# A two-layer decoder trunk: the router matrix stored as adjacent head and rest with wide rows, router and turn done by halves, the first expert's rests placed elsewhere, the expert loop written out

**Trace summary.** The page is one execution under the profiler, slowest core; times in us unless marked ns, Lnnn a source line. Parts: engine busy times, 40 slices in busy tenths (PEclk is TensorE's granted clock), DMA queues, the critical chain, the costliest instruction groups (busy, mean ns, idle before and its releaser), DMA issues.

```text
span 1638.1 us, 20583 instructions
## 1 busy us (share of the span) xinstructions
PE 1601.2 (98%) x7637; PEld 1331.7 (81%) x7638; DVE 1292.3 (79%) x1298; ACT 1024.6 (63%) x947; POOL 55.9 (3%) x54
## 2 busy tenths in 40 slices
PE   8999999999999999999999999999999999999996
PEld 7888788888788788878888888888887888888885
DVE  6794675445697566888989888989888989888887
ACT  4655543443465643776777776777776777777773
POOL 0000000000000001000000200000200000200000
PEclk9999999999999998999999999999999999999998
DMA  9543366555453355899999998999998999999992
GB/s 313 182 146 116 105 217 206 192 187 187 134 172 129 103 181 189 308 357 323 364 376 366 367 373 310 369 375 365 357 375 317 370 375 364 369 372 335 364 371 88
DMA packets 230696, 453.23 MB, mean 277 GB/s; under 512 B 9920, under 2 KB 15552, under 8 KB 230592
## 3 DMA queue, kind: packets, MB, share of 16 engines
q1 hardware_dynamic: 228400, 447.60, 77.4%
q10 hardware_dynamic: 2192, 4.23, 0.7%
HBM read 450.75 MB, written 1.05 MB: 276 GB/s over the span
## 4 chain that ended last, share of the span: by engine, by line
PE 89%; DVE 7%; ACT 2%; issue 1%; DMA 0%; DVEq 0%; SPq 0%; ACTq 0%
PE bank L1515 27%; PE bank L1517 27%; PE bank L1516 27%; PE bank L1990 3%; DVE split L424 2%; PE bank L1685 1%; ACT split L418 1%; DVE split L440 1%; PE bank L1905 1%; ACT split L435 1%; PE bank L1876 0%; PE bank L1877 0%; PE bank L1714 0%; PE bank L1713 0%; DMA raw<-w_in_dram 0%
## 5 line engine op out<-in xcount | busy, mean ns | idle before, releaser
L440 DVE TENSOR_TENSOR split<-raw,split 128x2048 fp32r<-128x2048 f32 x327 | 747.4, 2289 | 110.7 <-ACT split L435 106.6
L435 ACT CAST split<-raw 128x2048 fp32r<-128x2048 f32 x327 | 625.6, 1914 | 188.8 <-PE bank L1517 188.8
L1515 PE MATMUL bank<-split,xe_pair 128*128 128x512 f32 x784 | 310.3, 396 | 3.8 <-DVE split L440 2.2
L1517 PE MATMUL bank<-split,xe_pair 128*128 128x512 f32 x784 | 305.9, 390 | 0.0
L1516 PE MATMUL bank<-split,xe_pair 128*128 128x512 f32 x784 | 305.3, 389 | 0.0
L424 DVE TENSOR_TENSOR split<-raw,split 128x2048 fp32r<-128x2048 f32 (+3 forms) x96 | 208.2, 2175 | 111.3 <-ACT split L418 111.0
L418 ACT CAST split<-raw 128x2048 fp32r<-128x2048 f32 (+3 forms) x96 | 174.3, 1818 | 169.2 <-PE bank L1517 169.2
L1515 PE MATMUL bank<-split,xT 128*128 128x512 f32 (+2 forms) x544 | 218.5, 402 | 4.5 <-DVE split L424 2.4
L1516 PE MATMUL bank<-split,xT 128*128 128x512 f32 (+2 forms) x544 | 209.3, 385 | 0.0
L1517 PE MATMUL bank<-split,xT 128*128 128x512 f32 (+2 forms) x544 | 209.2, 385 | 0.0
L1515 PE MATMUL bank<-split,hT 128*128 128x512 f32 x488 | 190.7, 391 | 0.0
(11 more groups left out here) (246 smaller groups left out, 1620.3 us busy)
## 6 DMA issues: line engine op xcount, KB each, us to landing
raw<-moe_w_dram SPq DMA_DIRECT2D x330, 1024.0 KB, 6.1
raw<-w_in_dram SPq DMA_DIRECT2D x31, 1024.0 KB, 5.1
raw<-dense_w_dram SPq DMA_DIRECT2D x30, 1024.0 KB, 5.0
raw<-w_out_dram SPq DMA_DIRECT2D x8, 1024.0 KB, 5.1
early<-moe_w_dram SPq DMA_DIRECT2D x6, 1024.0 KB, 12.6
raw<-w_o_mla_dram SPq DMA_DIRECT2D x4, 1024.0 KB, 5.1
raw<-w_o_dsa_dram SPq DMA_DIRECT2D x4, 1024.0 KB, 5.2
raw<-w_in_dram SPq DMA_DIRECT2D x4, 912.0 KB, 5.3
```

The source lines that it names most:

```text
L435: act.copy(split[:, n % SPLIT, HEAD, :], landing(n, j)[:, :]).then_inc(heads_made, 1)
L440: dve.tensor_tensor(split[:, n % SPLIT, REST, :], landing(n, j)[:, :], split[:, n % SPLIT, HEAD, :].bitcast(F32), ALU.subtract).then_inc(r ...
L1515: pe.matmul(out_, act_[REST], w[HEAD], start=first, stop=False)
L1517: return pe.matmul(out_, act_[HEAD], w[REST], start=False, stop=last)
```

**Old kernel.**

| | before |
|---|---|
| median of 3 runs | 1639.26 us (1639.09 to 1640.32) |
| time of the profiled execution | 1640.06 us |
| its span in the trace | 1638.1 us |
| TensorE products, busy | 1601.2 us, 98% of the span |
| VectorE, busy | 1292.3 us, 79% |
| ScalarE, busy | 1024.6 us, 63% |
| share of the chain that ended last: PE, DVE, ACT | 89%, 7%, 2% |
| HBM read | 450.75 MB, 276 GB/s over the span |

**Reference program.**

```python
def swiglu(x, w1, w3, w2):
    return (jax.nn.silu(x @ w1) * (x @ w3)) @ w2

def moe_ffn(x, w_router, w1, w3, w2):       # w_router: 1024 x 8; w1, w3: 8 x 1024 x 3584; w2: 8 x 3584 x 1024
    t = x.reshape(B * S, D)
    logits = (t @ w_router).astype(jnp.float32)
    top_val, top_idx = lax.top_k(logits, TOP_K)
    top_w = jax.nn.softmax(top_val, axis=-1)
    comb = jnp.sum(jax.nn.one_hot(top_idx, N_EXPERTS, dtype=jnp.float32) * top_w[..., None], axis=1)
    y = jnp.zeros_like(t)
    for e in range(N_EXPERTS):
        y = y + comb[:, e:e + 1] * swiglu(t, w1[e], w3[e], w2[e])
    return y.reshape(B, S, D)

for l in range(DEPTH):
    h = mixer_sublayer(x, ...)
    x = layer_norm(ALPHA * x + h, ln1_g[l], ln1_b[l])
    f = swiglu(x, ...) if l % 2 == 0 else moe_ffn(x, ...)
    x = layer_norm(ALPHA * x + f, ln2_g[l], ln2_b[l])
```

**Modification.**

- The router's head and rest lie side by side for each block of 128 rows (8 columns of head, 8 of rest), with zeros behind the last, and one product reads a row of 160 columns: the 16 of its own block, and 144 that nobody reads. Two products a block take the place of three. The sums with the head and with the rest come out in two groups of 8 columns, and VectorE copies both out of the bank and adds them; all that follows reads the copy.
- The router's products of a tile begin with the first half of its turned blocks; the turn of the second tile waits for each half of the norm by itself, with warmers between. The numbers of warmers change.
- The rest of the first expert unit is no longer made ahead of the router's choice, but behind the one-hots; the rests of the gathered tokens and of the second and third unit follow it, ahead of the expert weights. The first expert's products wait for the rests of the gathered first half, and those of the second unit for the second half.
- The loop over experts 1 to 6 is written out on all engines: each job stands in the program by itself, with constants in the place of registers.

```diff
--- before.py
+++ after.py
@@ -82,6 +82,7 @@
 FLOOR = -3.2e38
 SCATTER = ((2, 3), (4, 5))
 FIRST_JOB = (0, 0)
+ROUTER_W = 160
 PAIR_BANKS = (7, 2, 3, 7)
 CREDIT = 1
 
@@ -237,13 +238,13 @@
         before = put("before", [P, P], r_km + 4096)
         ones = put("ones", [P, P], r_km + 4608)
         wr = put("wr", [P, KD * EXPERTS], r_km + 5120)
-        wrs = put("wrs", [P, 2, KD * EXPERTS], r_km + 5376, F32R)
         small = put("small", [P, 192], r_vm)
         rt = small[:, 0:160].rearrange("p (t n) -> p t n", t=T)
         r_list, r_top, r_keys = rt[:, :, 0:16], rt[:, :, 16:24], rt[:, :, 24:32]
         r_exp, r_comb, r_pos = (rt[:, :, 40 + 8 * i:48 + 8 * i] for i in range(3))
         r_one = rt[:, :, 72:76]
-        sel = put("sel", [P, T, EXPERTS], r_vm + 1024, F32R)
+        sel = put("sel", [P, T, EXPERTS], r_vm + 768, F32R)
+        wrs = put("wrs", [P, KD * 2 * EXPERTS + ROUTER_W], r_vm + 832, F32R)
         counters = put("counters", [P, 2, P], r_vm + 2048, F32R)
         cur = small[:, 160:164]
         pair_pos = small[:, 164:168]
@@ -458,9 +459,8 @@
         def all_jobs(eng, job):
 
             job(FIRST_JOB, "first")
-            with eng.Fori(1, EXPERTS - 1, 2) as j:
-                job((j, 0), "odd")
-                job((j, 1), "even")
+            for j in range(1, EXPERTS - 1):
+                job((j, 0), "odd" if j % 2 else "even")
             job((EXPERTS - 1, 0), "last")
             return crowded_experts(eng, lambda j, e: job(j, "extra"))
 
@@ -532,10 +532,8 @@
                     sp.dma_start(as_weights(landing(n, j), 4, W), src).then_inc(done, 16)
 
             expert_stream(FIRST_JOB, 0)
-            with sp.Fori(1, EXPERTS - 1, 2) as e:
+            for e in range(1, EXPERTS):
                 expert_stream((e, 0), e)
-                expert_stream((e, 1), e + 1)
-            expert_stream((EXPERTS - 1, 0), EXPERTS - 1)
 
             crowded_experts(sp, expert_stream)
             for t in range(T):
@@ -589,12 +587,11 @@
                 weights_of(j, e)
 
             pair_picks(FIRST_JOB, 1)
-            with pool.Fori(1, EXPERTS - 1, 2) as e:
+            for e in range(1, EXPERTS):
                 weights_of((e, 0), e)
-                weights_of((e, 1), e + 1)
-                pool.wait_ge(comb_tr, nth(1, (e, 1), 1 + CREDIT))
-                pair_picks((e, 1), e + 2)
-            weights_of((EXPERTS - 1, 0), EXPERTS - 1)
+                if e % 2 == 0:
+                    pool.wait_ge(comb_tr, nth(1, (e, 0), 1 + CREDIT))
+                    pair_picks((e, 0), e + 1)
             crowded_experts(pool, extra_pick)
 
         @block.gpsimd
@@ -651,6 +648,10 @@
 
             return b[:, 0:k * P].rearrange("p (k s) -> p k s", k=k)
 
+        def router_part(part):
+
+            return wrs[:, 0:KD * 2 * EXPERTS].rearrange("p (k i e) -> p k i e", k=KD, i=2)[:, :, part, :]
+
         def hT_of(g):
 
             return hT_odd if g % 2 else hT
@@ -693,7 +694,7 @@
             act.wait_ge(slot_ids, 4)
             act.dma_start(wr[:, :].rearrange("p (k e) -> p k e", k=KD), a["moe_router"][0].rearrange("(k p) e -> p k e", p=P)).then_inc(router_in, 16)
             act.wait_ge(router_in, 16)
-            act.copy(wrs[:, HEAD, :], wr[:, :]).then_inc(wr_ready, 1)
+            act.copy(router_part(HEAD), wr[:, :].rearrange("p (k e) -> p k e", k=KD)).then_inc(wr_ready, 1)
 
         def act_experts(act):
             act.wait_ge(exp_in, 1)
@@ -1002,9 +1003,14 @@
             layer_norm(1, x, w2_half, 2)
 
         def dve_experts(dve, step):
+
+            def gathered_rest(j, kind, h):
+                dve.wait_ge(gat_ev, own_gathered(j, kind, h))
+                rest_of(dve, [xeT[:, i, 4 * h:4 * h + 4, :] for i in (HEAD, REST)], blocks(bank[6 + h], 4), gat_rest)
+
             dve.wait_ge(slot_ids, 4)
 
-            lg = bank[6][:, 0:T * EXPERTS].rearrange("p (t e) -> p t e", t=T)
+            lg_head, lg_rest = (bank[6][:, :].rearrange("p (t n) -> p t n", t=T)[:, :, i * EXPERTS:(i + 1) * EXPERTS] for i in range(2))
             for i, ones_and in enumerate((before, ones)):
                 dve.tensor_copy(counters[:, i, :], ones_and[:, :]).then_inc(slot_ids, 1)
             r_sel = sel[:, :, :].bitcast(F32)
@@ -1012,16 +1018,20 @@
             dve.memset(pos_of[:, :, EXPERTS:], 0.0)
             step(dve.memset(flags[:, :], 0.0))
             dve.wait_ge(route_mm, 1)
+            dve.tensor_copy(r_list[:, :, 0:EXPERTS], lg_head)
+            step(dve.tensor_copy(r_exp, lg_rest))
+            step(dve.tensor_tensor(r_exp, r_exp, r_list[:, :, 0:EXPERTS], ALU.add))
+            dve.tensor_copy(r_list[:, :, 0:EXPERTS], r_exp)
             for t in range(T):
-                dve.max(r_top[:, t, :], lg[:, t, :])
-            step(dve.tensor_copy(r_list[:, :, 0:EXPERTS], lg))
+                ins = dve.max(r_top[:, t, :], r_exp[:, t, :])
+            step(ins)
             step(dve.tensor_copy(r_keys[:, :, 0:2], r_top[:, :, 0:2]))
             for t in range(T):
                 ins = dve.match_replace(out=r_list[:, t, :], in_to_replace=r_keys[:, t, :], in_values=r_list[:, t, :],
                                         imm_value=TAKEN)
             step(ins)
             dve.tensor_scalar(sel[:, :, :], r_list[:, :, 0:EXPERTS], TAKEN * 0.5, None, ALU.is_lt).then_inc(chosen, 1)
-            dve.tensor_tensor(r_exp, lg, r_top[:, :, 0:1].to_broadcast([P, T, EXPERTS]), ALU.subtract).then_inc(exp_in, 1)
+            dve.tensor_tensor(r_exp, r_exp, r_top[:, :, 0:1].to_broadcast([P, T, EXPERTS]), ALU.subtract).then_inc(exp_in, 1)
 
             dve.wait_ge(pos_mm, 1)
             pos = bank[5][:, 0:T * EXPERTS].rearrange("p (t e) -> p t e", t=T)
@@ -1029,6 +1039,11 @@
             for t in range(T):
                 ins = dve.tensor_scalar(pick[:, t, :], slot_no[:, 0:CAP], r_pos[:, t, 0:1], None, ALU.is_equal)
             ins.then_inc(pick_put, 1)
+            make_rest(dve, FIRST)
+            gathered_rest(FIRST_JOB, "first", 0)
+            make_rest(dve, FIRST + 1)
+            gathered_rest(FIRST_JOB, "first", 1)
+            make_rest(dve, FIRST + SPLIT - 1)
 
             E = EXPERTS
             dve.wait_ge(pos_mm, 2)
@@ -1042,8 +1057,6 @@
             dve.tensor_tensor(r_comb, r_exp, r_one[:, :, 2:3].to_broadcast([P, T, EXPERTS]), ALU.mult).then_inc(placed, 1)
             dve.wait_ge(placed, 1)
             dve.tensor_copy(cur[:, 2:4], r_comb[:, :, 0:1].rearrange("p t n -> p (t n)")).then_inc(comb_put, 1)
-            make_rest(dve, FIRST + 1)
-            make_rest(dve, FIRST + SPLIT - 1)
 
             for src, dst, by in ((over, s1, 1), (s1, s2, 2), (s2, s4, 4)):
                 step(dve.tensor_tensor(dst[:, E:2 * E], src[:, E:2 * E], src[:, E - by:2 * E - by], ALU.add))
@@ -1085,10 +1098,9 @@
                         job_rest(dve, j, m)
                         if scatters_ahead:
                             expert_out_rest(job_ahead(j), m)
-                if kind in OWN_GATHER:
+                if kind == "extra":
                     for h in range(2):
-                        dve.wait_ge(gat_ev, own_gathered(j, kind, h))
-                        rest_of(dve, [xeT[:, i, 4 * h:4 * h + 4, :] for i in (HEAD, REST)], blocks(bank[6 + h], 4), gat_rest)
+                        gathered_rest(j, kind, h)
                 if kind != "first":
                     job_rest(dve, j, 2)
 
@@ -1501,9 +1513,10 @@
                     make_rest(dve, LAYER + SPLIT - 1)
                 else:
                     dve.wait_ge(wr_ready, 1)
-                    dve.tensor_tensor(wrs[:, REST, :], wr[:, :], wrs[:, HEAD, :].bitcast(F32), ALU.subtract).then_inc(wr_ready, 1)
+                    dve.memset(wrs[:, KD * 2 * EXPERTS:].bitcast(F32), 0.0)
+                    dve.tensor_tensor(router_part(REST), wr[:, :].rearrange("p (k e) -> p k e", k=KD), router_part(HEAD).bitcast(F32),
+                                      ALU.subtract).then_inc(wr_ready, 1)
                     layer_norm(2, x, out_half, 3)
-                    rest(26 + SPLIT)
                     dve_experts(dve, step)
                     layer_norm(3, y, None)
 
@@ -1834,27 +1847,27 @@
                     if (kind, g, half, t) == ("w1", 1, 0, T - 1):
                         turn(0)
 
-        def pe_experts(pe, tp, turn_x, x_split):
-
-            w = [wrs[:, i, :].rearrange("p (k e) -> p k e", k=KD) for i in (HEAD, REST)]
+        def pe_experts(pe, tp, turn_x_half, x_split):
+
             for t in range(T):
-                keep_warm(pe, 4, 3 if t else 7)
+                keep_warm(pe, 4, 3 if t else 9)
                 if t:
-                    turn_x(3, t)
-                    keep_warm(pe, 4, 4)
-                x_split(3, t, 0)
-                x_split(3, t, 1)
+                    for h in range(2):
+                        turn_x_half(t, h)
+                        keep_warm(pe, 4, 4 * h + 1)
                 if t == 0:
                     pe.wait_ge(wr_ready, 2)
-                out_ = bank[6][:, t * EXPERTS:(t + 1) * EXPERTS]
```

(21 more changed lines are left out.)

**Estimate beforehand.** The prediction took the router as bound by TensorE waiting on a chain of small steps, the expert loop by TensorE itself. Router 5.4 us and loop 3.5 us gave 8.9 us less, 1630.4 us, 8 in 10 between 1626.5 and 1634.5.

**Effect.** The edit saved 0.8% of the run time.

| | before | changed |
|---|---|---|
| median, same session | 1639.17 us (4 runs, 1639.07 to 1640.32) | 1625.77 us (4 runs, 1625.09 to 1627.76) |
| ratio to before | | 0.992, 95% interval 0.9908 to 0.9932 |
| time of the profiled execution, span | 1640.06, 1638.1 us | 1625.77, 1624.1 us |
| TensorE products, busy | 1601.2 us | 1591.0 us |

The account below looks back on a forecast made before the run.

Parts of the forecast that it names:

- Second tile's router earlier by 4.5 us: Router: second tile's products start about 2.5 us earlier by halves; 16 wide products instead of 24 save about 2 more.
- The choice longer by 0.6 us: Router's choice: two copies and an addition were expected to cost about 0.6 us.
- The gather faster by half of 2.4 us: Gather after the choice: 6.03 us at half clock, about 3.6 at full; half of the 2.4 counted, 1.2 us.
- The wait behind the gather, 1.8 us: Between gather and first expert product: TensorE's wait of about 1.9 us for VectorE's rests nearly goes, 1.8 us saved.
- 1.5 us given back in the first job: First expert: VectorE makes later rests while it runs, so the fourth unit's rest comes late, about 1.5 us lost.
- Loop written out, 3.5 us: Expert loop: waits at its entry and two back edges go when written out, some 3.5 us saved.
- Written-out code late beside the weight stream: Expert loop, slower case: two stalls of 1.6 us in each of six jobs cost 19 us, about 1650; slower 0.03.

**Why the prediction was wrong: the clock was counted by half.**

The time fell from 1639.17 to 1625.77 us, ratio 0.992 (0.9908 to 0.9932); 1630.4 us was forecast, with 8 in 10 between 1626.5 and 1634.5. The direction was right, and the time lies 0.7 us below the range.

**The main cause of the outcome.** The router stretch, from the last product of the second layer's mixer to the first expert product, shrank from 25.47 to 16.07 us, and the expert jobs' loop by 4.1 us or more. Another trace of the old router, of a kernel in which only the loop had been written out, had 23.80 us, so 1.7 of the 9.4 us hang on the execution. In the router two things carry the gain, as the changed kernel shows with one of them taken back:

- With three products of 8 columns a block in the place of two, the stretch took 21.65 us, 5.6 more, and the kernel 1631.52 us. The granted clock fell to the lower of its levels, 1.2 GHz, behind each tile's 24 products (0.62 as the mean of the stretch behind the first tile). The 16 more products at 0.11 us each are 1.8 us of the 5.6 at most. With two products, of 16 or of 160 columns, it stays at 1.00 through the gather, in the kernel before too when only its matrix was changed. Whether the count or the width of 8 columns matters was not separated.
- With VectorE's rests in their old order the stretch took 21.40 us, 5.3 more, the first job 1.4 less, and the kernel 1629.74 us. About 1.0 of the 5.3 us is the clock again, which fell during that kernel's gather (mean of 0.78), behind a wait of TensorE of 1.4 us for the choice.

The two overlap, since together they are more than the 9.4 us. The halves add 1.0 us: with each tile turned and split as a whole the stretch took 17.03 us.

**Step by step.**

- *Second tile's router earlier by 4.5 us.* It ends 8.95 us after the mixer's last product, before 13.85: 4.9 us. Right in size, but two of its reasons were wrong. The earlier start had been put down to working by halves; they bring 1.0 of its 3.3 us, as the run with whole tiles shows, and the other 2.4 came in the kernel before with nothing but its matrix changed. The wide rows, named as what may hold the clock, don't: with rows of 16 columns the stretch took 16.01 us at a clock of 1.00. Two products a block in the place of three do it. The stretch ahead of the second tile's products in the kernel before had a mean clock of 0.67, and 1.00 with the new matrix alone:

```profile
624.37:629.05 4.68, 4.08 (x23) 3.92 (x23) 1.52 (x3) 1.75 (x3) 0.00 (x0) 0.67 0.09 13
```

```profile
621.70:625.00 3.30, 2.55 (x23) 2.38 (x23) 2.19 (x5) 1.81 (x3) 0.00 (x0) 1.00 0.16 46
```

- *The choice longer by 0.6 us.* Wrong in its sign. From the second tile's last product to the gather it is 3.63 us, before 3.97. VectorE's part, with the copies and the addition, did grow by 0.5 us (1.47 from its first operation to the choice, before 0.98), but the sum left out what the clock gives here: the counts behind it run at 0.25 us a product in the place of 0.35. One of them in the kernel before and in the changed one:

```profile
634.25 0.35 PE L1862 MATMUL bank<-sel,counters 128*128 128x8 f32 x1
```

```profile
627.93 0.25 PE L1876 MATMUL bank<-sel,counters 128*128 128x8 f32 x1
```

- *The gather faster by half of 2.4 us.* This is the term that failed: the gather takes 3.65 us, before 6.03, so all 2.4 came. With the step before it, these two stretches gave 2.1 us more than the sum had (1.2 and 0.9), the largest part of the miss.
- *The wait behind the gather, 1.8 us.* Right: it was 1.9 us and is gone. The order of rests as a whole is worth more, 4.0 us in the medians, since the first rest also leaves the way of the choice and the clock stays up in the gather.
- *1.5 us given back in the first job.* Right in kind: the first job takes 1.1 us longer to its first scatter (the first product that adds its output to the tokens), with TensorE waiting 1.2 us for a late rest.
- *Loop written out, 3.5 us.* Right in kind, rather low: 4.1 us between the first and the last scatter, and 6.6 us in the changed kernel with its loop put back, whose median was 1632.13 us; some 1.5 of these 6.6 are a fall of the clock behind a back edge. The waits read, 4.9 us less 1 of the first job, are 3.9 and had been counted as 3.5. With the loop alone written out the median fell by 2.0 us only; in its trace 2.0 us went into one wait on issue behind the last scatter, and what makes that wait stays open.
- *Written-out code late beside the weight stream.* It didn't come: between 660 and 1600 us the changed kernel shows no wait of TensorE on issue.

Router, first job, loop and end come to 12.3 us in the traces (9.4, less 1.1, and 4.1, less 0.1). The other 1.7 us of the traces' 14.0 lie ahead of the router, where both kernels have the same instructions but for the making of its matrix at about 607 us; the traces part already at the start of the span. TensorE's products between 9 and 12 us of the kernel before and of the changed one:

```profile
9.00:12.00 3.00, 2.69 (x6) 2.15 (x7) 1.90 (x3) 0.34 (x1) 0.00 (x0) 1.00 1.06 391
```

```profile
9.00:12.00 3.00, 2.86 (x11) 2.08 (x12) 1.73 (x2) 0.17 (x1) 0.00 (x0) 1.00 1.05 387
```

Six against eleven products. In the traces of the eleven kernels the mixer's last product starts between 615.65 and 620.06 us, in no order that follows the change, so this is taken as scatter between executions; how much of it is in the medians isn't shown. Part of the spread is the clock: the trace with 620.06 us has means of 0.83 in two stretches of 10 us ahead of the router where the changed kernel has 1.00. The range had no room for such scatter. Without the 1.7 us the traces give 12.3 us, and 1639.17 less 12.3 would be 1626.9 us, inside the range: that the time fell below it is in part luck, while the term of the clock was too small either way.

The Trainium skill, "TensorE: Matmul & The Clock Gate", section "What's actually happening", says that the gate sets the clock by how busy the array has been lately. In the run with three products TensorE was busy for 4.50 of 4.50 us in the stretch with the mean clock of 0.62, so this trace does not agree with the page if its busy is the profile's busy time. What in the 24 narrow products lets the clock fall, their number, their width of 8 columns or the 2.6 us that they last, was not separated.

The Trainium skill, "Advanced Engine Details and Errata", section "Control Flow Timing", gives a compare-and-branch some 108 ns. One back edge of the loop showed as a wait of 1.6 us on issue before and of 2.0 us in the changed kernel with its loop; so the branch alone would not price it, and the measured wait decides.

**What to carry to other kernels.**

Where a row of the windows shows a busy TensorE at half clock behind a burst of small products, cut the burst first: merging three products of 8 columns into two of 16 or 160 held the clock here, and it was worth more than the products' own time (5.6 us of the stretch, 1.8 of products). Order the vector engine's work by the wait that ends next on the critical chain, and let preparations for later units stand behind the first piece that the matrix engine can start with. Price a loop in a TensorE-bound kernel by its waits on issue and the waits for producers that restart late, on all engines, at each back edge, and by the granted clock behind each such wait.

**What the runs showed of the hardware that was not expected.**

- The clock fell while TensorE was busy without a gap: 24 products of 8 columns in 2.6 us were followed by 0.62 (mean of 4.5 us), 16 products in 1.7 us by 1.00, whether of 16 or of 160 columns. In the kernel before the clock fell within the second tile's 24 products, from the 17th on (0.35 us each in the place of 0.25).
- It also fell behind waits of TensorE: of 1.4 us for the choice with the rests in their old order (mean of 0.78 in the gather), of 3.4 us with only the matrix changed (0.66 in the first expert's first products), and of 1.9 to 2.0 us at a back edge of the loop in two kernels (0.76 and 0.72); the kernel before had a wait of 1.6 us there and kept 1.00, and so did a wait of 2.3 us at the second back edge of one of the two.
- A product with a row of 160 columns followed the one before after 0.11 us, as one of 8 or 16 did: the 144 unused columns cost nothing here.
- The same loop cost 4.1 us in one program and 6.6 us in another; of the difference some 1.5 us are the clock and 1.0 longer waits. A wait of VectorE at the same place near the end was 0.55 us in one program and 2.5 us, on issue, in another; the cause is not shown.
